# Sums of squares for two RMS norms: added up on GpSimd in f32 before TensorE reduces them

**Profile.** One profiled execution on the slowest core, in us unless ns is written; L12 is line 12 of the kernel. 1 busy time (PEld: TensorE's weight loads), 2 busy tenths in 40 slices (PEclk: granted clock), 3 DMA queues, 4 the chain that ended last, 5 costly groups with the idle time before them and its releaser, 6 DMA issues.

```text
span 2148.9 us, 36362 instructions; the slowest of 8 cores (2132.6 to 2148.9 us)
## 1 busy us (share of the span) xinstructions
PE 1840.0 (86%) x11819; PEld 895.4 (42%) x11819; DVE 1082.3 (50%) x1555; ACT 909.2 (42%) x1268; POOL 473.4 (22%) x536
## 2 busy tenths in 40 slices
PE   2556676766599999999999999999999999998897
PEld 0122333343245544554454445444544454454443
DVE  1676666663334752665275427542764365346212
ACT  1755556471235433634372436234623452254110
POOL 2573344131001200210032203210321132012001
PEclk8667888869799999999999999999999999998998
DMA  9294666478653365346525642664266436532543
GB/s 180 87 192 97 135 143 142 99 133 122 166 178 109 119 196 177 99 140 198 163 76 186 216 147 75 200 214 131 86 218 202 119 112 208 159 107 68 151 134 107
DMA packets 149958, 310.98 MB, mean 145 GB/s; under 512 B 20144, under 2 KB 25648, under 8 KB 149248
## 3 DMA queue, kind: packets, MB, share of 16 engines
q1 hardware_dynamic: 135008, 261.46, 40.0%
q0 software_dynamic: 14768, 47.20, 12.5%
HBM read 301.86 MB, written 57.32 MB: 167 GB/s over the span
## 4 chain that ended last, share of the span: by engine, by line
PE 69%; DVE 13%; issue 6%; DMA 6%; ACT 4%; POOL 1%; DVEq 1%; ACTq 0%; POOLq 0%; SPq 0%
PE psum L819 26%; PE psum L711 12%; PE psum L619 11%; PE psum L758 5%; PE psum L693 3%; DMA mem_g<-xs 2%; PE psum L616 2%; DMA mem_r<-xs 2%; DVE mem_w L1344 2%; DVE mem_w L1366 2%; PE psum L663 2%; PE psum L632 1%; DVE mem_o L1366 1%; DVE mem_g L1497 1%; DVE mem_w L1360 1%
## 5 line engine op out<-in xcount | busy, mean ns | idle before, releaser
L819 PE MATMUL psum<-mem_g,mem_r 128*128 128x512 bf16 x2816 | 629.1, 380 | 7.2 <-DVE mem_g L1516 7.2
L819 PEld LDWEIGHTS psum<-mem_g,mem_r 128*128 128x128 bf16 x2816 | 275.4, 98 | 342.3 <-issue 11.1
L711 PE MATMUL psum<-mem_g,mem_r 128*128 128x512 bf16 x1408 | 342.6, 380 | 15.8 <-DVE mem_g L1497 13.9
L1584 DVE TENSOR_TENSOR mem_g<-mem_q,psum 128x512 bf16<-128x512 f32 x176 | 120.9, 687 | 445.7 <-PE psum L819 372.0
L1192 ACT ACTIVATE mem_q<-psum 128x512 f32<-128x512 f32 x176 | 105.1, 597 | 453.6 <-PE psum L819 375.7
L1245 ACT ACTIVATE mem_g<-psum 128x1024 bf16<-128x1024 f32 x224 | 226.6, 1019 | 115.0 <-PE psum L663 103.5
L1841 POOL TENSOR_TENSOR mem_m<-mem_g 128x512 bf16<-128x512 f32 x64 | 82.5, 1289 | 734.2 <-DVE mem_g L1497 734.2
L619 PE MATMUL psum<-xn,mem_r 128*128 128x512 bf16 x896 | 209.0, 382 | 8.2 <-ACT mem_x L1075 7.6
L711 PEld LDWEIGHTS psum<-mem_g,mem_r 128*128 128x128 bf16 x1408 | 122.3, 97 | 154.2 <-issue 21.5
L758 PE MATMUL psum<-mem_q,mem_o 128*128 128x512 bf16 x512 | 124.0, 390 | 53.5 <-DVE mem_g L1511 38.1
L1174 ACT ACTIVATE mem_t<-mem_g 128x512 bf16<-128x512 f32 x64 | 40.3, 630 | 255.5 <-DVE mem_g L1511 255.5
(11 more groups left out here) (242 smaller groups left out, 2498.2 us busy)
## 6 DMA issues: line engine op xcount, KB each, us to landing
mem_r<-wf_s SPq DMA_DIRECT2D x528, 256.0 KB, 2.6
mem_r<-wi_s SPq DMA_DIRECT2D x140, 256.0 KB, 3.0
mem_r<-xs SPq DMA_DIRECT2D x36, 512.0 KB, 12.8
wf_s<-w_ffn POOLq DMA_DIRECT2D x33, 512.0 KB, 15.6
mem_g<-xs SPq DMA_DIRECT2D x64, 256.0 KB, 4.7
o_y<-mem_g SPq DMA_DIRECT2D x64, 256.0 KB, 3.4
mem_x<-xs SPq DMA_DIRECT2D x28, 512.0 KB, 4.2
mem_kv<-Vscr SPq DMA_DIRECT2D x12, 768.0 KB, 4.8
```

The lines of the kernel that those rows point to most:

```text
L711: m = pe.matmul(bank(dbank(n, d)), lhsT=ring[:, slot_of(n, k), j, :], rhs=hmid[:, f, :], start=(f == 0), stop=(f == NFF - 1))
L819: m = pe.matmul(bank(gu_bank(f, w)), lhsT=ring[:, slot_of(n, k), kc, :], rhs=xn2[:, kc, :], start=(kc == 0), stop=(kc == 7))
L1584: dve.tensor_tensor(out=hmid[:, f, :], in0=sg[f % 2], in1=bank(gu_bank(f, "u")), op=ALU.mult).then_inc(*dve_ffn.on(n, "h", f))
```

**Timings so far.**

| | before |
|---|---|
| time, median of 3 runs | 2150.84 us (2150.32 to 2151.13) |
| the profiled execution | 2150.53 us, span of its slowest core 2148.9 us |
| spans of the 8 cores | 2132.6 to 2148.9 us |
| TensorE (PE) busy | 1840.0 us, 86% of the span |
| VectorE (DVE) busy | 1082.3 us, 50% |
| ScalarE (ACT) busy | 909.2 us, 42% |
| GpSimd (POOL) busy | 473.4 us, 22% |
| mean granted TensorE clock | 0.93 |
| share of PE in the chain that ended last | 69% |

**Reference program.**

```python
def rmsnorm(x, g):
    xf = x.astype(jnp.float32)
    y = xf * lax.rsqrt(jnp.mean(xf * xf, axis=-1, keepdims=True) + RMS_EPS)
    return (y * g.astype(jnp.float32)).astype(x.dtype)

xn = rmsnorm(xp, norm_mix[l])
u, gate, q, k, v = project_in(xn, w_in[l])          # D_MODEL = 1024 -> 2560
y_lru, c_new, h_last = lru_group(u, gate, ...)
y_att = prompt_attention(q, k, v).astype(xp.dtype)
xp = xp + merge_groups(y_lru, y_att, out_norm_lru[l], out_norm_attn[l], w_out[l])
xp = xp + swiglu(rmsnorm(xp, norm_ffn[l]), w_gate[l], w_up[l], w_down[l])
...
y_prompt = rmsnorm(xp, norm_final)
```

**Patch.** The squares of the eight chunks of x (n = 10 to 15) are made by GpSimd instead of ScalarE, added up in f32 as they come, cast to bf16 and reduced by one product, at f = 20 of GU. For x2 the chunks d = 0 to 6 are squared and added up in f32 and cast; that sum and the square of d = 7 are reduced by two products. The loads of x are issued at f = 1, 2, 10 and 14 instead of 2, 4, 11 and 13. The norm of x for n up to 9 is left as it is.

```diff
+        sum_x = [view(mem_q, 12288 + 2048 * i, [128, SUB]) for i in range(2)]
+        sum_xb = view(mem_q, 14336, [128, SUB], BF16)
+        sum_2 = [u_main[:, 2 + i, 3:3 + SUB] for i in range(2)]
...
-                    sp.wait_ge(*act_x.at(n, "sq", i - 2))
+                    sp.wait_ge(*(act_x.at(n, "sq", i - 2) if n == 9 else pool_x.at(n, "sq", 2 * (i - 2) + 1)))
...
-                if n + 2 <= LAST and f in (2, 4, 11, 13):
-                    sp_x(sp, n + 2, (2, 4, 11, 13).index(f))
+                if n + 2 <= LAST and f in (1, 2, 10, 14):
+                    sp_x(sp, n + 2, (1, 2, 10, 14).index(f))
...
+            if n > 9:
+                pe.wait_ge(*pool_x.at(n, "sum"))
+                pe.matmul(bank(b), lhsT=ones_d[:], rhs=sum_xb, start=True, stop=True).then_inc(*pe_x.on(n, 3))
+                return
             pe.wait_ge(*act_x.at(n, "sq", i))
...
         def pe_x2s(pe, n, d):
-            if d == 0:
+            if d < 6:
+                return
+            if d == 6:
                 pe.wait_ge(*act_x.at(n + 2, "ln")) if n + 2 <= LAST else pe.wait_ge(*act_ffn.at(n - 1, "ln2"))
             pe.wait_ge(*pool_ffn.at(n, "x2q", d))
-            pe.matmul(bank(1), lhsT=ones_d[:], rhs=x2q[d % 4], start=(d == 0), stop=(d == 7), skip_group_check=True).then_inc(*pe_ffn.on(n, "x2s", d))
+            pe.matmul(bank(1), lhsT=ones_d[:], rhs=x2q[d - 4], start=(d == 6), stop=(d == 7), skip_group_check=True).then_inc(*pe_ffn.on(n, "x2s", d))
...
-                if f in (8, 10, 15, 17) and n + 2 <= LAST:
-                    pe_xs(pe, n + 2, (8, 10, 15, 17).index(f))
+                if f == 20 and n + 2 <= LAST:
+                    pe_xs(pe, n + 2, 0)
...
-                if n + 2 <= LAST and f in (5, 7, 13, 15):
-                    act_sq(act, n + 2, (5, 7, 13, 15).index(f))
...
                 if c >= 2:
-                    dve.wait_ge(*pe_ffn.at(n - 2, "x2s", 5 if c == 2 else 7))
+                    dve.wait_ge(*pe_ffn.at(n - 2, "x2s", 7))
...
                 for kc in range(8):
                     pool_cast(pool, n + 2, kc)
+                    if kc % 2:
+                        pool_sum(pool, n + 2, kc - 1)
+                        pool_sum(pool, n + 2, kc)
+                pool.wait_ge(*pool_x.at(n + 2, "add", 7))
+                pool.tensor_scalar(out=sum_xb, in0=sum_x[0], scalar1=1.0, scalar2=1.0, op0=ALU.mult, op1=ALU.mult).then_inc(*pool_x.on(n + 2, "sum"))
+
+        def pool_sum(pool, n, kc):
+            x = xst(n, kc // 2)[:, kc % 2, :]
+            if kc == 0:
+                pool.wait_ge(*pe_mix.at(n - 2, "out", 7))
+            elif kc > 1:
+                pool.wait_ge(*pool_x.at(n, "add", kc - 1))
+            pool.tensor_tensor(out=sum_x[kc > 0], in0=x, in1=x, op=ALU.mult).then_inc(*pool_x.on(n, "sq", kc))
+            if kc > 0:
+                pool.wait_ge(*pool_x.at(n, "sq", kc))
+                pool.tensor_tensor(out=sum_x[0], in0=sum_x[0], in1=sum_x[1], op=ALU.add).then_inc(*pool_x.on(n, "add", kc))
...
         def pool_x2(pool, n, d):
             pool.wait_ge(*dve_ffn.at(n, "add", d))
-            if d >= 4:
-                pool.wait_ge(*pe_ffn.at(n, "x2s", d - 4))
-            elif n < LAST:
-                pool.wait_ge(*dve_gates.at(n + 1, "carry"))
-            elif d == 0:
-                pool.wait_ge(*end_out.at("conv"))
-            pool.tensor_tensor(out=x2q[d % 4], in0=x1[:, d, :], in1=x1[:, d, :], op=ALU.mult).then_inc(*pool_ffn.on(n, "x2q", d))
+            if d == 0:
+                pool.wait_ge(*(dve_gates.at(n + 1, "carry") if n < LAST else end_out.at("conv")))
+            if 1 < d < 7:
+                pool.wait_ge(*pool_ffn.at(n, "add", d - 1))
+            if d == 7:
+                pool.tensor_tensor(out=x2q[3], in0=x1[:, d, :], in1=x1[:, d, :], op=ALU.mult).then_inc(*pool_ffn.on(n, "x2q", d))
+                return
+            pool.tensor_tensor(out=sum_2[d > 0], in0=x1[:, d, :], in1=x1[:, d, :], op=ALU.mult).then_inc(*pool_ffn.on(n, "sq", d))
+            if d > 0:
+                pool.wait_ge(*pool_ffn.at(n, "sq", d))
+                pool.tensor_tensor(out=sum_2[0], in0=sum_2[0], in1=sum_2[1], op=ALU.add).then_inc(*pool_ffn.on(n, "add", d))
+            if d == 6:
+                pool.wait_ge(*pool_ffn.at(n, "add", d))
+                pool.tensor_scalar(out=x2q[2], in0=sum_2[0], scalar1=1.0, scalar2=1.0, op0=ALU.mult, op1=ALU.mult).then_inc(*pool_ffn.on(n, "x2q", d))
```

More of the change, by code:

```diff
@@ L1815, in pool_GU @@
                     pool_cast(pool, n + 2, kc)
+                    if kc % 2:
[13 more added lines that the diff above has]
+                pool.tensor_tensor(out=sum_x[0], in0=sum_x[0], in1=sum_x[1], op=ALU.add).then_inc(*pool_x.on(n, "add", kc))
         def pool_yl(pool, n, c):
             if c == 0:
-                if n + 1 <= LAST:
+                if n + 1 <= 9:
                     pool.wait_ge(*act_x.at(n + 1, "sq", 3))
-                else:
+                elif n == LAST:
                     pool.wait_ge(*kf_out[0].at(n, 2))
```

**After the run.** Run time stayed within half a per cent, down by 0.2%.

Over 16 executions of each kernel the changed one takes 2146.73 us (median; 2151.16 us before), ratio 0.998 with a 95% interval of 0.9971 to 0.9989: about 4.4 us less, where 8.3 us were forecast. The interval is 2.4 to 6.2 us of 2151. A part of the executions was disturbed; all ratios here leave those out, while medians and ranges include them.

The account below looks back on a forecast made before the run. TensorE was taken to set the pace in the changed stages. From 2150.8 us, minus 19.4 for removed products, plus 8 for waits and 3 for stretched VectorE, came about 2142.5 us, range 2134 to 2151.

Parts of the forecast that it names:

- The worth of a product: Gate/up and attention/down stages: each product costs TensorE 0.216 us, so removing 90 saves 19.4 us.
- A wait of about 1.1 us in each of seven stages: Attention/down stage: TensorE waits for GpSimd's square of d = 6, add and cast for x2; 8 us together.
- TensorE's own arrival: Attention/down stage: TensorE reaches the product for the x2 sum at about 1338.3, the sum at about 1339.4.
- I take 3 us for both stages: Gate/up and attention/down stages: longer GpSimd work stretches overlapping VectorE work and can delay the convolution; 3 us.
- The rival for the other side: Head boundaries and gate waits: VectorE stretched about a microsecond at some 25 places, giving about 2158 us; slower 0.10.

**Why the prediction missed.**

The forecast was 2142.5 us: 19.4 us from 90 products, less 8 us of a new wait in the attention/down stages, less 3 us for VectorE stretched by GpSimd. It had the direction, the engine that paces, and both kinds of cost. Each cost was taken too small, and one cause of the larger one, GpSimd's own operations stretched by VectorE, was not in it; about half of the forecast gain is what was measured (4.4 of 8.3 us).

- **The main cause of the measured outcome.** The gate/up stage (GU) holds the product for the norm of x, the attention/down stage (DB) those for the norm of x2. TensorE waits 1.79 us, in six of seven attention/down stages, for GpSimd to square, add and cast the seventh chunk of x2. With only the product for that sum moved into the next stage, and GpSimd doing the same work, the kernel takes 2135.34 us (ratio 0.993) instead of 2146.73 us (0.998), and the stage of n = 10 takes 66.56 instead of 68.57 us, of which 0.22 us is the moved product. This wait is why a change that takes 90 products away gives 0.2% and not 0.7%.
- **The worth of a product held.** "90 x 0.216 = 19.4 us, all on the engine that sets the end" is what the stages show: the gate/up stage fell from 80.77 to 79.26 us, 1.51 us for seven products. With the norm of x alone changed the kernel took 2140.29 us, ratio 0.9953, for 42 products of 9.1 us.
- **"A wait of about 1.1 us in each of seven stages" is the step that failed, by its size.** It is the chain after the last chunk but one: GpSimd's square, add and cast, against TensorE's arrival. The prediction took 1.3 us for the add and 0.73 us, the mean of another cast, for the cast. The add took 1.53 us and the cast 1.09 us, which with 0.45 us of handovers makes 4.36 us from the square's start to the product, where about 3.7 was assumed. TensorE's own arrival was right to 0.1 us. The wait is 1.79 us in six stages; for n = 8, where the cast got ahead of VectorE's mask and took 0.62 us, it is about 1.3 us, on all eight cores. Together that is 12 us instead of 8.
- **What that step left out.** The prediction priced the stretch of VectorE by GpSimd, but read GpSimd's durations as fixed. The stretch runs both ways: the cast is 0.62 us when it starts ahead of a mask and 1.09 us when it starts behind one. The chain of three GpSimd operations was the tight link, so the stretch counted in full there.
- **"I take 3 us for both stages", for VectorE stretched by GpSimd, was too small and in part in the wrong stage.** 40 of the 48 gate/up stages of n = 8 to 13 on the eight cores took 79.25 or 79.26 us, seven products below 80.77 us, although the convolution's operations rose from a mean of 798 to 869 ns over the kernel. The other eight were 0.2 to 1.1 us longer. In six of them TensorE waited for a tile of weights that landed late, a cost that the prediction did not have; in one, on core 1, a gate product waited 0.31 us longer for VectorE; the eighth, 0.23 us, was not traced. Together the long stages cost 1.1 us on core 1 and 0.6 us as the mean of the cores. Neither kernel without the change to x has such a stage; whether the earlier loads of x delay the tiles stays open. The attention/down stages lost 0.63 us each, 4.4 us over seven; leaving the six adds out brought all of it back.
- **The rival for the other side**, a microsecond at each of some 25 head boundaries and gate waits, did not come: most stretched masks delayed no product, and only two values products of the stage of n = 10 moved when the adds were left out, by 0.63 us together. Its sum does not come out either: 25 places of a microsecond and the 8 us give 2150.8 - 19.4 + 8 + 25 = 2164 us, where 2158 was stated. With the norm of x2 alone changed the direction did turn, to 2157.01 us (1.0031): seven waits of 1.79 us and 4.4 us of stretch outweigh 10.4 us for 48 products.

The sum with the measured sizes: -19.4 + 12.0 + 4.4 = -3.0 us, inside the measured interval of -6.2 to -2.4 us; with the 0.6 us of the long gate/up stages it is -2.4 us, at the interval's edge. The attention/down stage adds up too: 67.43 us before, less 1.30 for six products, plus 1.79 and 0.63, is 68.55 us, and 68.57 was read. That the 0.63 us goes by way of the masks is read from the timelines; the run without adds shows only that the adds cause it.

**What to carry to other kernels.**

Before giving products of a saturated TensorE to GpSimd, find the last link: the time from the last input's arrival to the moment at which TensorE, in its program order, asks for the result. Here three chained GpSimd operations took 4.4 us against 2.6 us until TensorE asked for the result, and the cure was to ask one stage later, at no cost in work. Give a GpSimd operation that overlaps VectorE instructions with two SBUF inputs a range and not its mean, 0.62 to 1.09 us for the cast here, and take the upper end where it is on the tight link. Time a change that has two halves by halves: here one gave 0.5% and the other took 0.3%, and together they looked like a small gain.

**What the runs showed of the hardware.**

- Two VectorE operations with one input in PSUM kept their time beside GpSimd: the two products of the head's output (`dve_heads`) took 1.40 us together while a GpSimd add of 1.53 us ran beside most of them, and 1.40 us in the kernel before where GpSimd was idle. An f32 operation of the recurrence (128x512, both inputs in SBUF) took 1.52 us beside the adds and 0.68 us at the same place without them.
- The same add of x2 took 1.26 to 1.54 us and the same square 1.04 to 1.82 us on GpSimd in the changed kernel, so one mean of such a group is a weak estimate for a single link.
- Cores with the same program reach the gate/up stage of n = 8 at different times: in the kernel before between 570.3 us (core 5) and 584.1 us (core 4), and core 1 at 583.0 us there and at 568.9 us in the run without adds, which has the same code ahead of it. The 48 gate/up stages that follow on the eight cores of the kernel before last 80.76 or 80.77 us each. The spread ahead of the stages that the change touches is larger than the change, and stage durations resolve what the median of whole times does not.
